# Mixture-of-experts block: gated, accumulating scatter of expert outputs, and bias rows spread by GpSimd

### Which function is being tuned?

```python
logits = (xn @ w_router + b_router).astype(jnp.float32)
top_val, top_idx = lax.top_k(logits, TOP_K)          # 4 of 32 for each token
gates = jax.nn.softmax(top_val, axis=-1)
...                                                  # pairs sorted by expert, padded to blocks of 128 slots
def expert_block(args):
    toks, e = args
    h = x_pad[toks]
    gate = jnp.minimum(h @ w_gate[e] + b_gate[e], SWIGLU_LIMIT)
    up = jnp.clip(h @ w_up[e] + b_up[e], -SWIGLU_LIMIT, SWIGLU_LIMIT)
    glu = gate * jax.nn.sigmoid(SWIGLU_ALPHA * gate)
    return ((up + 1.0) * glu) @ w_down[e] + b_down[e]
...
return jax.ops.segment_sum(y_slots[dest] * g_sorted[:, None], tok_sorted, num_segments=T)
```

### What does the change do?

- The index table of the scatter holds token rows instead of pair rows; a padding slot points to a spare row of its own behind the 512 sums.
- A table with the gate of each slot is made by three multiplies of VectorE, 48 small matmuls and a copy, after the index tables.
- ScalarE's copy of the expert output out of PSUM is scaled by the slot's gate, and the scatter adds to the sums in DRAM. The 640 rows are filled with zeros early in the kernel.
- At the end four tiles of sums are read, and each is added to the residual once.
- The DMA of a bias loads one row; GpSimd copies it over the 128 partitions, behind the gather and ahead of the scatter of its block.

```diff
@@ -233,18 +239,17 @@
         hbl = sb("h_block_T_lo", [P, KT, P], F32R, scope=mo)
         now_x = sb("gather_rows", [P, 1], I32, scope=mo)
         now_y = sb("scatter_rows", [P, 1], I32, scope=mo)
+        now_g = sb("scatter_gates", [P, 1], scope=mo)
         SG = sb("gate_swish", [P, D], scope=mo)
         bd4 = sb("down_bias_rows", [P, D], scope=mo)
         gmapT = sb("gate_of_expert_T", [P, P], scope=mo)
         UP = sb("up_act", [P, D], scope=mo)
         HB = sb("h_block", [P, D], scope=mo)
         YB = sb("y_block", [P, D], scope=mo)
-        YG = [[raw2[:, 4 * tt + k, :] for k in range(TOPK)] for tt in range(3)] + \
-            [[buf[:, :] for buf in (SG, UP, HB, XB)]]
         g_fin = sb("norm_final_g", [P, D], scope=mo)
 
         xn2_d = nc.dram_tensor("xn2_rows", (SEQ, D), F32, kind="Internal").ap()
-        y_d = nc.dram_tensor("y_pair_rows", (SEQ * TOPK, D), F32, kind="Internal").ap()
+        sum_d = nc.dram_tensor("y_sums", (SEQ + P, D), F32, kind="Internal").ap()
 
 
         sems = {}
@@ -391,8 +396,8 @@
         block = ctx.enter_context(nc.Block())
 
 
-        def bias_rows(name, e):
-            return t_in[name][0][ds(e, 1), :].rearrange("o d -> (o d)").partition_broadcast(P)
+        def bias_of(name, e):
+            return t_in[name][0][ds(e, 1), :]
 
         @block.sync
...
@@ -429,6 +434,9 @@
             param(g2[:, :], t_in["rwkv_g2"][0])
             param(w_rout[:, :, :], t_in["w_router"][0].rearrange("(p k) e -> p k e", k=KT))
             param(b_rout[:, :], t_in["b_router"][0].partition_broadcast(P))
+            for tt in range(TT + 1):
+                sp.dma_start(sum_d[tt * P:(tt + 1) * P, :], VX[:, 0:2, :].rearrange("p a t -> p (a t)"))\
+                    .then_inc(S("sums_zeroed"), 16)
             for n in range(NRAW, IN_CH):
                 in_load(n)
             for c in range(OUT_CH):
...
@@ -449,8 +457,8 @@
 
             sp.wait_ge(lo_done, MOE0)
             first_loads(0, 4)
-            sp.dma_start(BG[:, :], bias_rows("moe_b_gate", 0)).then_inc(S("gate_bias_in"), 16)
-            sp.dma_start(BU[:, :], bias_rows("moe_b_up", 0)).then_inc(S("up_bias_in"), 16)
+            sp.dma_start(BG[0:1, :], bias_of("moe_b_gate", 0)).then_inc(S("gate_bias_in"), 16)
+            sp.dma_start(BU[0:1, :], bias_of("moe_b_up", 0)).then_inc(S("up_bias_in"), 16)
...
@@ -477,10 +485,10 @@
             def block_loads(i):
                 e = expert(i)
                 sp.wait_ge(S("gate_bias"), i)
-                sp.dma_start(BG[:, :], bias_rows("moe_b_gate", e)).then_inc(S("gate_bias_in"), 16)
+                sp.dma_start(BG[0:1, :], bias_of("moe_b_gate", e)).then_inc(S("gate_bias_in"), 16)
                 loads(i, 0, wg_v, e)
                 sp.wait_ge(S("up_bias"), i)
-                sp.dma_start(BU[:, :], bias_rows("moe_b_up", e)).then_inc(S("up_bias_in"), 16)
+                sp.dma_start(BU[0:1, :], bias_of("moe_b_up", e)).then_inc(S("up_bias_in"), 16)
                 loads(i, 8, wu_v, e)
                 loads(i, 16, wd_v, expert(i - 1))
 
...
@@ -499,15 +507,7 @@
 
             sp.wait_ge(S("y_stored"), nb * 16)
             for tt in range(TT):
-                rows = y_d[tt * P * TOPK:(tt + 1) * P * TOPK, :].rearrange("(p k) d -> p k d", k=TOPK)
-                for f in range(2):
-                    landed = S(f"y_pairs_in{tt}{f}")
-                    if tt < 3:
-                        sp.dma_start(raw2[:, 4 * tt + 2 * f:4 * tt + 2 * f + 2, :], rows[:, 2 * f:2 * f + 2, :])\
-                            .then_inc(landed, 16)
-                    else:
-                        for k in (2 * f, 2 * f + 1):
-                            sp.dma_start(YG[tt][k], rows[:, k, :]).then_inc(landed, 16)
+                sp.dma_start(raw2[:, tt, :], sum_d[tt * P:(tt + 1) * P, :]).then_inc(S(f"sums_in_{tt}"), 16)
             for tt in range(TT):
                 for f in range(2):
...
@@ -521,6 +521,7 @@
         def _(pool):
             ch = Chain(pool, "pool_chain")
             pool.memset(par_rows[:, :], 0.0).then_inc(S("consts_ok"), 1)
+            pool.memset(VX[:, 0:2, :], 0.0).then_inc(S("consts_ok"), 1)
 
             def keep(buf, view, pattern, base, cm, op, fill=0.0):
...
@@ -643,10 +645,22 @@
                     .then_inc(S("rms_ok"), 1)
 
 
-            last_x, last_y = pool.to_reg(SEQ - 1), pool.to_reg(SEQ * TOPK - 1)
+            last_x = pool.to_reg(SEQ - 1)
             pool.wait_ge(S("xn2_stored"), 16 * TT)
             pool.wait_ge(S("x2T_ps"), TT)
             ch.link(pool.memset(XB[:, :], 0.0))
+
+            def spread_bias(i):
+                for which, rows, name in ((0, BG, "gate_bias"), (1, BU, "up_bias")):
+                    pool.wait_ge(S(name + "_in"), i * 16 + 16)
+                    if not (isinstance(i, int) and i == 0):
+                        pool.wait_ge(S(name), i)
+                    pool.sem_inc(S("index_ready"), 1)
+                    pool.partition_broadcast(rows[:, :], rows[0:1, :], channels=P).then_inc(S("bias_spread"), 1)
+                    pool.wait_ge(S("bias_spread"), i * 2 + which + 1)
+                    pool.sem_inc(S("index_ready"), 1)
+
+            spread_bias(0)
             pool.wait_ge(S("gates_ok"), 1)
             gm = gmap[:, :].rearrange("p (t e) -> p t e", e=NE)
             for k in range(TOPK):
@@ -677,9 +691,14 @@
                 pool.wait_ge(S("y_act"), rows_ready)
                 pool.sem_inc(S("index_ready"), 1)
                 pool.indirect_dma_start(
-                    out=y_d, out_offset=bass.IndirectOffsetOnAxis(ap=now_y[:, :].bitcast(U32), axis=0),
-                    in_=YB[:, :], in_offset=None,
-                    bounds_check=last_y, oob_is_err=False).then_inc(S("y_stored"), 16)
+                    out=sum_d, out_offset=bass.IndirectOffsetOnAxis(ap=now_y[:, :].bitcast(U32), axis=0),
+                    in_=YB[:, :], in_offset=None, compute_op=ALU.add).then_inc(S("y_stored"), 16)
+
+            def y_may_go(j, links):
+
+                ic.base, ic.n = links + ch.n, 0
+                ic.link(pool.tensor_copy(now_g[:, :], slot_gate[:, ds(j, 1)]))
+                pool.sem_inc(S("y_free"), 1)
 
             gather(0, 0)
             pool.wait_ge(S("tables_ok"), 1)
...
@@ -691,12 +710,14 @@
             def block_pool(i):
                 first = isinstance(i, int)
                 pool.wait_ge(S("xT_ps"), i + 1)
-                gather(i + 1, 0 if first else i * 2 - 3)
-                if not first:
-                    scatter(i - 2, i * 2 - 2, i - 1)
-                if not first:
+                gather(i + 1, 0 if first else i * 3 - 4)
+                spread_bias(i)
+                if first:
+                    pool.wait_ge(S("slot_gates"), 1)
+                else:
+                    scatter(i - 2, i * 3 - 3, i - 1)
                     pool.wait_ge(S("y_stored"), i * 16 - 16)
-                pool.sem_inc(S("y_free"), 1)
+                y_may_go(i - 1, 1 if first else i * 3 - 2)
 
             block_pool(1)
             with pool.Fori(0, NE - 2) as it:
@@ -706,10 +727,10 @@
                     i = it + NE
                     with pool.If(i < nb):
                         block_pool(i)
-            scatter(last_blk - 1, nb * 2 - 3, last_blk)
+            scatter(last_blk - 1, nb * 3 - 4, last_blk)
             pool.wait_ge(S("y_stored"), last_blk * 16)
-            pool.sem_inc(S("y_free"), 1)
-            scatter(last_blk, nb * 2 - 2, nb)
+            y_may_go(last_blk, nb * 3 - 3)
+            scatter(last_blk, nb * 3 - 2, nb)
             pool.wait_ge(S("y_stored"), nb * 16)
             pool.wait_ge(S("xb_in"), nb * 16 + 16)
...
@@ -738,7 +759,7 @@
 
             act.wait_ge(w_used, w_count)
             act.wait_ge(S("y_free"), free)
-            act.activation(YB[:, :], pair[2][:, :], ACT.Copy).then_inc(S("y_act"), 1)
+            act.activation(YB[:, :], pair[2][:, :], ACT.Copy, scale=now_g[:, 0:1]).then_inc(S("y_act"), 1)
 
         def swish(act, i, w_count):
             act.wait_ge(w_used, w_count)
@@ -747,13 +768,13 @@
             act.activation(SG[:, :], pair[0][:, :], ACT.Gelu_apprx_sigmoid).then_inc(S("swish_ok"), 1)
 
         def gate_bias(act, i):
-            act.wait_ge(S("gate_bias_in"), i * 16 + 16)
+            act.wait_ge(S("bias_spread"), i * 2 + 1)
             if not (isinstance(i, int) and i == 0):
                 act.wait_ge(S("swish_ok"), i)
             act.activation(pair[0][:, :], BG[:, :], ACT.Copy).then_inc(S("gate_bias"), 1)
 
         def up_bias(act, i):
-            act.wait_ge(S("up_bias_in"), i * 16 + 16)
+            act.wait_ge(S("bias_spread"), i * 2 + 2)
             if not (isinstance(i, int) and i == 0):
                 act.wait_ge(S("up_ok"), i)
             act.activation(pair[1][:, :], BU[:, :], ACT.Identity, bias=onesf[:, 0:1]).then_inc(S("up_bias"), 1)
...
@@ -811,6 +832,8 @@
                     act.wait_ge(w_used, n + 1)
                 else:
                     act.wait_ge(S("group_ps"), parts_before(g) + c + 1)
```

(48 more changed lines are left out.)

### What does the profiler show before the change?

The page is one execution under the profiler, slowest core; times in us unless marked ns, Lnnn a source line. Parts: engine busy times, 40 slices in busy tenths (PEclk is TensorE's granted clock), DMA queues, the critical chain, the costliest instruction groups (busy, mean ns, idle before and its releaser), DMA issues.

```text
span 1626.5 us, 29442 instructions
## 1 busy us (share of the span) xinstructions
PE 1525.0 (94%) x10381; PEld 1258.3 (77%) x10381; DVE 1311.5 (81%) x1445; ACT 1090.1 (67%) x1302; POOL 244.6 (15%) x249
## 2 busy tenths in 40 slices
PE   7999978889769999999999999999999999999990
PEld 6877768877658888888888888888888888888870
DVE  4247455545579999999999999999999999999977
ACT  4245431113447888788888888888888888888851
POOL 6000321101100311122211100010101000101112
PEclk9999999999879999999999999999999999999995
DMA  6311110002569999999999999999999999999946
GB/s 227 93 59 40 40 40 3 4 5 80 216 229 368 420 411 406 414 409 411 408 406 416 406 407 405 408 406 403 408 404 408 405 400 407 412 400 407 405 196 265
DMA packets 88202, 490.22 MB, mean 301 GB/s; under 512 B 13952, under 2 KB 15148, under 8 KB 38220
## 3 DMA queue, kind: packets, MB, share of 16 engines
q1 hardware_dynamic: 78636, 472.52, 73.0%
q0 software_dynamic: 9360, 16.80, 2.7%
q10 hardware_dynamic: 144, 0.00, 0.0%
HBM read 485.60 MB, written 20.97 MB: 311 GB/s over the span
## 4 chain that ended last, share of the span: by engine, by line
PE 76%; DVE 9%; DMA 7%; issue 5%; ACT 2%; DVEq 0%; POOL 0%; POOLq 0%; ACTq 0%; SPq 0%
PE banks L359 62%; PE banks L1633 5%; DMA expert_w_raw<-in_moe_w_down_dram 4%; DVE expert_w_lo L300 3%; ACT expert_w_hi L295 1%; DVE residual L1615 1%; PE banks L1726 1%; PE banks L1896 1%; PE banks L1893 1%; DMA expert_w_raw<-in_moe_w_gate_dram 1%; DMA expert_w_raw<-in_moe_w_up_dram 1%; PE banks L1878 1%; PE banks L1710 1%; PE banks L1831 1%; DVE up_act L1089 1%
## 5 line engine op out<-in xcount | busy, mean ns | idle before, releaser
L300 DVE TENSOR_TENSOR expert_w_lo<-expert_w_raw,expert_w_hi 128x1024 fp32r<-128x1024 f32 x768 | 893.7, 1220 | 72.6 <-ACT expert_w_hi L295 65.1
L295 ACT ACTIVATE expert_w_hi<-expert_w_raw 128x1024 fp32r<-128x1024 f32 x768 | 765.0, 1055 | 112.5 <-DMA expert_w_raw<-in_moe_w_up_dram 38.1
L359 PE MATMUL banks<-expert_w_hi,x_block_T_hi 128*128 128x512 f32 x992 | 389.3, 392 | 0.0
L359 PE MATMUL banks<-expert_w_lo,x_block_T_hi 128*128 128x512 f32 x992 | 386.9, 390 | 0.0
L359 PE MATMUL banks<-expert_w_hi,x_block_T_lo 128*128 128x512 f32 x992 | 386.1, 389 | 0.0
L359 PE MATMUL banks<-expert_w_hi,h_block_T_hi 128*128 128x512 f32 x544 | 217.6, 400 | 7.8 <-DVE h_block_T_lo L1075 3.6
L359 PEld LDWEIGHTS banks<-expert_w_lo,x_block_T_hi 128*128 128x128 f32 x992 | 186.2, 188 | 39.4
L359 PEld LDWEIGHTS banks<-expert_w_hi,x_block_T_lo 128*128 128x128 f32 x992 | 186.4, 188 | 38.1
L359 PEld LDWEIGHTS banks<-expert_w_hi,x_block_T_hi 128*128 128x128 f32 x992 | 186.4, 188 | 37.8
L359 PE MATMUL banks<-expert_w_lo,h_block_T_hi 128*128 128x512 f32 x544 | 213.7, 393 | 0.0
L359 PE MATMUL banks<-expert_w_hi,h_block_T_lo 128*128 128x512 f32 x544 | 213.4, 392 | 0.0
(11 more groups left out here) (353 smaller groups left out, 1755.1 us busy)
## 6 DMA issues: line engine op xcount, KB each, us to landing
expert_w_raw<-in_moe_w_gate_dram SPq DMA_DIRECT2D x128, 1024.0 KB, 12.5
expert_w_raw<-in_moe_w_up_dram SPq DMA_DIRECT2D x128, 1024.0 KB, 13.1
expert_w_raw<-in_moe_w_down_dram SPq DMA_DIRECT2D x128, 1024.0 KB, 13.0
gate_bias_rows<-in_moe_b_gate_dram SPq DMA_DIRECT2D x32, 512.0 KB, 11.4
up_bias_rows<-in_moe_b_up_dram SPq DMA_DIRECT2D x32, 512.0 KB
w_raw<-in_w_in_dram SPq DMA_DIRECT2D x24, 512.0 KB, 3.7
expert_w_raw<-y_pair_rows SPq DMA_DIRECT2D x6, 1024.0 KB, 10.1
residual<-in_x_dram SPq DMA_DIRECT2D x8, 512.0 KB, 5.0
```

Source lines behind the costliest of these rows:

```text
L295: act.activation(self.hi[:, k % self.nhl, 0:width], self.raw[:, k % self.nraw, 0:width], ACT.Copy)\
L300: dve.tensor_tensor(self.lo[:, k % self.nhl, 0:width], self.raw[:, k % self.nraw, 0:width], self.hi[:, k % self.nhl, 0:width].bitcast(F32) ...
L359: last = pe.matmul(o, lhs, rhs, start=start and t == 0, stop=stop and t == 2, skip_group_check=preset)
```

### How long did it take before?

| | |
|---|---|
| median of 3 runs | 1633.84 us (1630.9 to 1635.97) |
| the profiled execution | 1628.32 us |
| its span | 1626.5 us |
| busy: TensorE, its weight loads | 94%, 77% |
| busy: VectorE, ScalarE, GpSimd | 81%, 67%, 15% |
| mean granted clock of TensorE | 0.97 |
| DMA | 490.22 MB, 301 GB/s over the span; about 405 to 415 GB/s in the expert blocks |

### What did the forecast say?

The prediction took TensorE to set the pace in the expert stage, with GpSimd's bias copy deciding the outcome. It summed 1634 - 3 - 10 + 2 + 4 + 1 + 37 = 1665 us, range 1618 to 1745.

### What happened to the run time?

About level: a run takes 0.49% less time than it did.

The changed kernel takes 1623.97 us (median of 9 runs, 1619.4 to 1628.83) against 1631.34 us before (9 runs, 1628.83 to 1635.97): ratio 0.9951, 95% interval 0.9934 to 0.9968. It is faster by about 7 us; slower was forecast. The profiled execution took 1625.84 us, its span is 1624.1 us.

A forecast was written before the change was run, and what follows sets the result against it.

The forecast's parts named there:

- the copy's cost, +37 us: Expert loop: GpSimd's bias copy over the partitions, estimated at 3 us, stalls TensorE 1.2 us in each of 31 blocks.
- the way to the other side: Expert loop: the copy ends within 1.8 us, so the kernel takes about 1628 us, or 1622; faster was given 0.34.
- The mechanism behind it: Expert loop: ScalarE's gate bias waits for the copy ahead of the next block's splits; beyond 1.8 us TensorE stalls.
- DMA, about -3 us in the loop: Expert loop: 1 MB less replicated bias a block, plus the accumulating scatter's read-and-write, moves the loop by only about -3 us.
- The shorter end, -10 us: Kernel end: four plain adds replace sixteen gated ones, the norm steps then bound it, about 17 us instead of 27.
- the slower last scatter, +2 us: Kernel end: the last scatter also reads its target and writes the padding rows, giving back 2 us.
- The setup, +4 us: Before block 0: the slot gates need three more multiplies, 48 small matmuls and a few links, +4 us.
- The zeros, +1 us: Early in the kernel: writing 2.5 MB of zeros costs +1 us.

### Why was the prediction wrong?

The forecast was 1665 us, slower, and the time was 1623.97 us. It lies inside the range, 1618 to 1745 us, but the direction was wrong.

**The main cause of the measured time.** The gain of 7 us is made at the end of the kernel: from the first add of expert output to the last instruction it takes 21.5 us instead of 31.2, since 12 of 16 passes over 128x1024 are gone. Against these 9.6 us stand 3.1 us more ahead of the first expert block and 1.2 us more behind the last; the expert loop is 1.5 us shorter. The gain is kept only because the second part of the change makes room for the first. The accumulating scatter alone makes the kernel 26 us slower (1658.99 against 1632.49 us), as its expert loop grows from 1104.8 to 1144.2 us, waiting for loads of weights; the bias copies alone leave it where it was (1633.68 us, ratio 1.0012). Together the loop takes 1103.2 us.

**The step that failed: the copy's cost, +37 us.** The copy of one bias row over 128 partitions was put at 3 us, by estimate from a fill of 0.95 us, and from that a stall of 1.2 us in each of 31 blocks. It takes 1.3 us undisturbed and 1.5 us in the loop, less than the 1.8 us that the prediction itself had worked out as free, and the stall is nil: the expert loop got 1.5 us shorter. The whole miss of the direction is this one size; the way to the other side that the prediction named (a copy that ends within 1.8 us, time about 1628 us, or less if the setup hides) is what happened. By the prediction's own terms the second of these times is 1628 - 5 = 1623 us, where it wrote 1622.

**The mechanism behind it stands.** The prediction held that a copy of up to 1.8 us is free and that every further microsecond stalls TensorE once a block. With the gate copy made twice in each block the two take 3.78 us, and TensorE waits 1.98 us in each of 30 blocks, as this rule gives. The expert loop grew by 88.1 us, 2.8 us a block. A wait of 1.98 us lengthens its block by 2.3 us, and that is about 68 of the 88 us. The other 20 us the prediction didn't have: after 14 of the 30 waits the granted clock was at its lower level for some 3 us (0.51 in the window behind one of them), eight matmuls took up to 3.5 us instead of 1.95, and the block another 1.6 us.

**DMA, about -3 us in the loop: near as a sum, by luck.** It measured -1.5 us. The prediction took the dropped bias rows and the adding scatter for two things that matter little, since TensorE sets the pace; they are large and nearly cancel. The DMA engines had little to spare before: they moved 407 GB/s in the loop, ScalarE waited 93 us in all for loads that landed about 13 us after their issue, and from 980 us on eight of these loads stand in the chain of waits. The adding scatter needs about 50 us more of all 16 engines than one that only writes (6.8% of 1658.8 us against 3.9% of 1619.6 us, at the same 25.18 MB); with the add left out the loop fell from 1144.2 to 1109.1 us. Dropping the 33 MB of replicated bias rows makes the room: the queue of the weight and bias loads took 70.0% of 1658.8 us with them and 67.5% of 1624.1 us without, 65 us less. With the old scatter the same dropping shortened the loop by 4.1 us, to 1100.7. A chain that runs on TensorE says who is last, not how far behind the next one is.

**The shorter end, -10 us, and the slower last scatter, +2 us:** the stages measured -9.6 and +1.2 us. The last scatter itself took 6.1 us in the chain of waits instead of 3.2, and 3.3 us when it wrote the same rows without adding, so what lengthens it is the add and not the padding rows. Reading the first sums back gave 1.5 us of it back (3.4 us instead of 5.0). For the end the prediction counted from the first add to the last norm step, 27 us before and 17 us after. In that count the changed kernel took 17.3 us, but two misses cancel in it: with the scatter part alone it is 12.4 us, so the norm steps bind less than was thought, and with the copies GpSimd, which computes the scale of the norm, starts 3.8 us after even the second sum of squares is there, a pause that the prediction didn't have and that costs 4.9 us (the whole end takes 16.6 us with the scatter part alone and 21.5 us in the changed kernel).

**The setup, +4 us:** +3.1 us, but for another reason. The multiplies, the 48 matmuls and the links named in the prediction cost 0.8 us (routing 47.7 us with the scatter part alone, 46.9 before): most of them are done while the first gather is under way. The rest is two pauses of GpSimd of 7.9 and 7.7 us around its first two copies. With block 0's bias replicated by DMA, so that the first copy comes later, routing takes 47.7 us again.

**The zeros, +1 us:** not to be told. The mixer of the six kernels that have them took 420.5 to 428.4 us in one execution each; without them it took 420.7 us before and 430.7 us with the bias copies alone.

What stays open: whether the pause of GpSimd at the end can be hidden was not tried. The loop of the profiled execution is 2.5 us shorter with the copies alone than with the whole change; about 1 us of it shows in the chains of waits, where TensorE stands for a split of VectorE at three places in the changed kernel (0.5, 0.7 and 0.9 us) and at two with the copies alone (0.7 and 0.3 us). All these stage times are from one execution of each kernel.

### What carries over to other kernels?

Before adding traffic to a loop, look at its rate and at the time from issue to landing, not only at the chain of waits: two resources can be at their limit at once, and one part of a change may only pay for another. An add in a DMA's store costs engine time that the byte counts don't show, so compare shares of time. A stall can cost more than its length, since TensorE's clock may be lower behind it. Where the estimate of one length turns the sign of the sum, give both sides nearly even weight, and place GpSimd's first use of a new kind of instruction where nobody waits for it.

### What did the runs show of the hardware?

- A pause without any instruction stands ahead of GpSimd's first copy over the partitions (7.9, 7.9, 7.5 and 6.5 us in four kernels) and ahead of the elementwise work that follows (7.7, 7.1, 7.4 us in three). A longer pause stands at the end of the kernel: from the landing of the last scatter to GpSimd's first step it took 11 us in four kernels with copies (1599.06 to 1610.00 in the changed one), and with the scatter alone that step came as soon as its sum was there, 5.9 us after the landing. In the loop, where copies alternate with one-column copies and indirect DMAs, there is none. The Trainium skill, "GPSIMD Engine Reference", section "Instruction dispatch", gives about 6 us for loading code at the first call of a freshly loaded kernel, with no instruction in the profile. The trace agrees in kind, with 6.5 to 7.9 us; that it is this was not isolated here.
- A copy of 4 KB from one partition to 128 takes GpSimd 1.3 us alone, against 0.95 us for filling the same 128x1024 f32, and 1.5 to 1.8 us on average in the loop.
- A one-column copy on GpSimd, 0.18 us at best, lasted 9.5 us beside back-to-back splits on VectorE, over about eight of them, and this was its median in the kernel with the up bias copied twice. Such a copy ahead of a gather is a risk in a loop with VectorE nearly full.
- After a wait of 2 us TensorE's matmuls came at the pace of the lower clock for some 3 us in 14 of 30 cases (granted clock 0.51 in the window looked at), and at full pace in the other 16 (1.00 in the one looked at).
